# A transformer layer with sparse attention: compression blocks added by VectorE, output weights multiplied as plain float32

## The diff under test

The copies into `kcs` and the additions of GpSimd go. VectorE reads the keys and values in PSUM with a stride of 16 tokens, adds the positions and writes the blocks itself, in eight instructions of 64 partitions. ScalarE takes over one copy of queries. The four output units are no longer split: TensorE multiplies the raw float32 weights with the merged rows, which ScalarE copies once in float32. ScalarE splits up0 to up3, and VectorE up0 to up2, where they split output units before. The loads of the output units are queued ahead of those of the residual rows (`xres`) and of the rows of the layer norms (`ln`). Two buffers for high parts take units from up0 on, not from out2 on, and ten short matmuls in front of the FFN become three of float32.

```diff
-           + [(186, LATE + 2, LAST, LATE)] + [(at, U["out2"], LAST, U["out0"]) for at in (123, 139)])
+           + [(186, LATE + 2, LAST, LATE)] + [(at, U["up0"], LAST, U["out0"]) for at in (123, 139)])
+WHOLE = [n for n, (name, _, _) in enumerate(UNITS) if name.startswith("out")]
+SPLIT = [n for n in range(len(UNITS)) if n not in WHOLE]
...
+    def block_tokens(kind, g, parity):
+        rows = wide((KC_BANK, VC_BANK)[kind])[g * HEAD_DIM:(g + 1) * HEAD_DIM, :]
+        return bass.AP(tensor=rows.tensor, offset=rows.offset + parity,
+                       ap=[list(rows.ap[0]), [2, CT], [CMP_STRIDE, CB - 1]])
...
# loads
-        for n in range(U["kb"], LATE + 4):
+        for n in range(U["kb"], U["up0"]):
             load_unit(n)
         sp.wait_ge(row_max, SEGS)
...
-        for n in range(LATE + 4, len(UNITS)):
+        for n in range(U["up0"], len(UNITS)):
             load_unit(n)
...
# GpSimd
-        pool.wait_ge(pos_in, 16)
-        for kind in range(2):
-            ...
-                    pool.tensor_tensor(cx_raw[kind][:, tiles, g * CB:(g + 1) * CB - 1],
-                                       seq[:, 0, :, late:late + CB - 1],
-                                       pos_t[:, kind, tiles].unsqueeze(2).to_broadcast([P, CT // 2, CB - 1]),
-                                       ALU.add).then_inc(cx_ready, 1)
...
# ScalarE
-        for name in ("kb", "q0", "q1"):
-            split(U[name])
-        act.wait_ge(unit_done, U["kb"])
-        for g in range(KV):
-            rows = slice(g * HEAD_DIM, (g + 1) * HEAD_DIM)
-            act.activation(kcs[g][0:HEAD_DIM, :], wide(KC_BANK)[rows, :], ACT.Copy).then_inc(kc_staged, 1)
-            act.activation(kcs[g][HEAD_DIM:P, 0:SEQ - 1], wide(KC_BANK)[rows, 1:SEQ], ACT.Copy).then_inc(kc_staged, 1)
-        for name in ("q2", "q3"):
+        for name in ("kb", "q0", "q1", "q2", "q3"):
             split(U[name])
...
-        for name in ("v1", "cmp_w1_0"):
-            split(U[name])
+        split(U["v1"])
+        act.wait_ge(unit_done, U["q3"] + 1)
+        act.activation(q_rows[:, 1, :], ps[:, Q_BANK[1], :], ACT.Copy).then_inc(q_copied[1], 1)
+        blocks_high(0)
+        split(U["cmp_w1_0"])
...
-        split(U["out0"])
-        split(U["out1"])
         act.wait_ge(exp_warm, 1)
         act.activation(warm[:, :], eps[:, :], ACT.Sqrt).then_inc(sqrt_warm, 1)
         for half in range(2):
             act.wait_ge(merged_turned, half + 1)
-            act.activation(turned_hi[:, half * HT:(half + 1) * HT, :],
-                           ps[:, MT_BANK + half, :].rearrange("p (t q) -> p t q", t=HT), ACT.Copy).then_inc(mt_hi_ready, 1)
-            split(U[f"out{half + 2}"])
-        for name in ("up0", "up1", "up2"):
+            act.activation(turned[:, half * HT:(half + 1) * HT, :],
+                           ps[:, MT_BANK + half, :].rearrange("p (t q) -> p t q", t=HT), ACT.Copy).then_inc(mt_ready, 1)
+        for name in ("up0", "up1", "up2", "up3"):
             split(U[name])
...
-            if q >= 2:
-                split_half(U["up3"], q - 2)
...
# VectorE
+        def blocks(kind):
+            dve.wait_ge(pos_in, 16)
+            dve.wait_ge(edge_ready, kind + 1)
+            for g in range(KV):
+                for parity in range(2):
+                    rows = slice(parity * HEAD_DIM, (parity + 1) * HEAD_DIM)
+                    dve.tensor_tensor(cx_raw[kind][rows, :, g * CB:(g + 1) * CB - 1], block_tokens(kind, g, parity),
+                                      pos_t[rows, kind, :].unsqueeze(2).to_broadcast([HEAD_DIM, CT, CB - 1]),
+                                      ALU.add).then_inc(cx_ready, 1)
...
-        for name in ("q0", "q1"):
+        for name in ("q0", "q1", "q2", "q3"):
             split(U[name])
-
         dve.wait_ge(unit_done, U["kb"])
-        for g in range(KV):
-            rows = slice(g * HEAD_DIM, (g + 1) * HEAD_DIM)
-            dve.tensor_copy(kcs[KV + g][0:HEAD_DIM, :], wide(VC_BANK)[rows, :]).then_inc(vc_staged, 1)
-            dve.tensor_copy(kcs[KV + g][HEAD_DIM:P, 0:SEQ - 1], wide(VC_BANK)[rows, 1:SEQ]).then_inc(vc_staged, 1)
-        for name in ("q2", "q3", "v0"):
-            split(U[name])
+        blocks(0)
+        split(U["v0"])
         keys_low("swa", KB_BANK)
         split(U["v1"])
-        dve.wait_ge(unit_done, U["q3"] + 1)
-        dve.tensor_copy(q_rows[:, 1, :], ps[:, Q_BANK[1], :]).then_inc(q_copied[1], 1)
+        blocks(1)
+        blocks_low(0)
         split(U["cmp_w1_0"])
...
-        merge(0)
-        split_half(U["out0"], 0)
-        merged_low(0)
-        ...
-        for name in ("out3", "up0"):
+        for half in range(2):
+            merge(half)
+        for name in ("up0", "up1", "up2"):
             split(U[name])
...
-        split(U["up1"])
-        split(U["up2"])
...
# TensorE
+        def out_product(k, parts):
+            n, t = U["out0"] + k // 2, k % 2
+            whole_ready(n)
+            for i in parts:
+                done = pe.matmul(sum_part(i), turned[:, k, :], raw_of(n)[:, t, SUM_PARTS[i]], start=k == 0, stop=k == KT - 1)
+            return done
...
-        for _ in range(10):
-            pe.matmul(ps[:, UP_BANK[1], :], turned_hi[:, 0, :], turned_hi[:, 0:HT, :].rearrange("p t q -> p (t q)"),
+        for _ in range(3):
+            pe.matmul(ps[:, UP_BANK[1], :], turned[:, 0, :], turned[:, 0:HT, :].rearrange("p t q -> p (t q)"),
                       start=True, stop=True)
```

More of the change, by code:

```diff
@@ L104, with ring @@
 HI_RING = ([(43 + 8 * i, 0, LAST, 0) for i in range(3)] + [(169 + 8 * i, 0, U["q3"], 0) for i in range(2)]
-           + [(186, LATE + 2, LAST, LATE)] + [(at, U["out2"], LAST, U["out0"]) for at in (123, 139)])
-def ring(places):
-    slots, before, uses, holder, count = [], [], [], {}, {}
-    for n in range(len(UNITS)):
+           + [(186, LATE + 2, LAST, LATE)] + [(at, U["up0"], LAST, U["out0"]) for at in (123, 139)])
+WHOLE = [n for n, (name, _, _) in enumerate(UNITS) if name.startswith("out")]
+SPLIT = [n for n in range(len(UNITS)) if n not in WHOLE]
+def ring(places, members):
+    slots, before, uses, holder, count = {}, {}, {}, {}, {}
+    for n in members:
         usable = [s for s, place in enumerate(places) if place[1] <= n <= place[2]]
         slot = min(usable, key=lambda s: (holder.get(s, -1), s))
-        slots.append(slot)
-        before.append(holder.get(slot))
-        uses.append(count.get(slot, 0))
+        slots[n] = slot
+        before[n] = holder.get(slot)
+        uses[n] = count.get(slot, 0)
         holder[slot] = n
-        count[slot] = uses[-1] + 1
+        count[slot] = uses[n] + 1
     return slots, before, uses
 def low_parts(n, half):
-    return 2 * n + half + 1
-RAW_SLOT, RAW_BEFORE, RAW_USE = ring(RAW_RING)
-HI_SLOT, HI_BEFORE, _ = ring(HI_RING)
+    return 2 * SPLIT.index(n) + half + 1
+RAW_SLOT, RAW_BEFORE, RAW_USE = ring(RAW_RING, range(len(UNITS)))
+HI_SLOT, HI_BEFORE, _ = ring(HI_RING, SPLIT)
 def attention_units():
@@ L162 @@
 SPLIT0 = U["cmp_w1_1"]
-BESIDE = [(n, half) for n in range(SPLIT0, U["out0"]) for half in range(2)]
+BESIDE = [(n, half) for n in SPLIT if SPLIT0 <= n < U["out0"] for half in range(2)]
 CLOSING = {u["block0"] + len(u["blocks"]) - 1: u for u in ATT if u["closes"]}
@@ L346, in layer @@
     v_cmp = sb("v_cmp", 185, [CB, KV, 2 * HEAD_DIM], F32R)
-    kcs = [sb(f"kcs{i}", 147 + 4 * i, [P, SEQ]) for i in range(2 * KV)]
     cx_raw = [sb(f"cx_raw{i}", 131 + 8 * i, [P, CT, KV * CB]) for i in range(2)]
@@ L369, in layer @@
     side_b = sb("side_b", 151, [P, D_MODEL])
+    turned = sb("turned", 165, [P, KT, P])
     turned_hi = sb("turned_hi", 165, [P, KT, P], F32R)
@@ L423, in layer @@
     t_cmp_ready = sem("t_cmp_ready")
-    kc_staged = sem("kc_staged")
-    vc_staged = sem("vc_staged")
     cx_ready = sem("cx_ready")
@@ L471, in layer @@
     merged_turned = sem("merged_turned")
-    mt_hi_ready = sem("mt_hi_ready")
-    mt_lo_ready = sem("mt_lo_ready")
+    mt_ready = sem("mt_ready")
     sum_part_done = sem("sum_part_done")
@@ L502, in unit, with raw_of @@
         return buffers[slots[n]][:, 0:tiles * cols].rearrange("p (t c) -> p t c", t=tiles)
+    def raw_of(n):
+        return unit(w_raw, RAW_SLOT, n)
+    def block_tokens(kind, g, parity):
+        rows = wide((KC_BANK, VC_BANK)[kind])[g * HEAD_DIM:(g + 1) * HEAD_DIM, :]
+        return bass.AP(tensor=rows.tensor, offset=rows.offset + parity,
+                       ap=[list(rows.ap[0]), [2, CT], [CMP_STRIDE, CB - 1]])
     def hi_of(n):
@@ L624, in _ @@
         pool.tensor_copy(xol[:, :, :], xl[:, :, OWN:SEQ]).then_inc(own_copied, 1)
-        pool.wait_ge(pos_in, 16)
-        for kind in range(2):
[L629 to L632, removed]
-            for g in range(KV):
-                seq = kcs[KV * kind + g][:, :].rearrange("p (c t two) -> p two t c", t=CT // 2, two=2)
-                for late in range(2):
-                    tiles = slice(late * CT // 2, (late + 1) * CT // 2)
```

(42 more changed lines are left out.)

## The program it belongs to

```python
def compress_blocks(blocks, pos, w1, w2):     # blocks: 63 windows of 32 tokens, one every 16 tokens
    h = jax.nn.gelu(jnp.einsum('bclgd,ldf->bcgf', blocks + pos[:, None, :], w1))
    return jnp.einsum('bcgf,fd->bcgd', h, w2)

# hybrid_mixer: q, k, v of two attentions from u @ w_in
    k_cmp = compress_blocks(kc[:, idx], pos_k, w1k, w2k)
    v_cmp = compress_blocks(vc[:, idx], pos_v, w1v, w2v)
    ...                                       # compressed, selected and window attention, y_a and y_b
    merged = jax.nn.sigmoid(gate_a) * y_a + jax.nn.sigmoid(gate_b) * y_b
    return merged @ w_out

# reference, depth 1
    h = layer_norm(alpha * h + mix, ln1_g[l], ln1_b[l])
    ff = jnp.square(jax.nn.relu(h @ w_up[l])) @ w_down[l]
    h = layer_norm(alpha * h + ff, ln2_g[l], ln2_b[l])
```

## The kernel as it stood

| what | value |
|---|---|
| time, median of 3 runs (lowest to highest) | 317.73 us (316.69 to 327.22) |
| the profiled execution's own time; span of its slowest core | 315.61 us; 313.7 us |
| busy over the span: TensorE, VectorE, ScalarE, GpSimd | 293.2, 260.8, 223.0, 61.3 us |
| TensorE busy from 32 to 55 us; from 55 to 110 us | 17.93 of 23 us; 54.91 of 55 us |
| TensorE busy from 187 to 208 us; from 208 to 226 us | 19.36 of 21 us; 15.02 of 18 us |
| bytes a core reads; rate from 187 to 208 us | 70.57 MB; 332 GB/s |

### Its profile

How to read it: one execution, slowest core, us unless ns; L and a number is a source line. 1 busy time by engine, 2 the same in 40 slices (tenths; PEclk the granted TensorE clock), 3 DMA queues, 4 the chain that set the end, 5 groups by cost and what they waited for, 6 DMA issues and landing times.

```text
span 313.7 us, 4397 instructions; the slowest of 8 cores (312.0 to 313.7 us)
## 1 busy us (share of the span) xinstructions
PE 293.2 (93%) x1581; PEld 246.0 (78%) x1581; DVE 260.8 (83%) x380; ACT 223.0 (71%) x340; POOL 61.3 (20%) x63
## 2 busy tenths in 40 slices
PE   7899975999999999999999999987999999999991
PEld 3688844999998887788887786765788888888891
DVE  2478999477986979999997999998999889889486
ACT  3565992195777698989689995925969779779430
POOL 4003297017011410793353000000000000000000
PEclk9999999899999999999999999997999999999997
DMA  7999798022794068403038999999999999999001
GB/s 140 313 326 334 247 294 258 7 67 73 217 330 187 0 181 297 195 0 136 0 134 262 252 361 336 338 337 335 337 345 332 345 341 334 337 338 338 28 2 67
DMA packets 12134, 71.39 MB, mean 228 GB/s; under 512 B 1424, under 2 KB 1696, under 8 KB 4944
## 3 DMA queue, kind: packets, MB, share of 16 engines
q1 hardware_dynamic: 11808, 70.36, 67.8%
q0 software_dynamic: 304, 0.74, 1.0%
HBM read 70.57 MB, written 0.52 MB: 227 GB/s over the span
## 4 chain that ended last, share of the span: by engine, by line
PE 68%; DVE 21%; DMA 5%; issue 2%; ACT 2%; POOL 1%; SPq 0%; DVEq 0%
PE ps L1246 50%; DVE w_lo L941 12%; PE ps L1435 4%; PE ps L1287 4%; PE ps L1422 4%; PE ps L1407 4%; DMA w_raw<-w_q 3%; DMA x_raw<-x_t 2%; DVE pt_lo L1077 1%; PE ps L1616 1%; DVE k_slc L949 1%; DVE kcs L995 1%; DVE kcs L994 1%; ACT k_slc L706 1%; DVE stats L1174 1%
## 5 line engine op out<-in xcount | busy, mean ns | idle before, releaser
L941 DVE TENSOR_TENSOR w_lo<-w_raw,w_hi 128x1024 fp32r<-128x1024 f32 (+3 forms) x130 | 149.3, 1196 | 12.3 <-ACT w_hi L699 11.6
L699 ACT ACTIVATE w_hi<-w_raw 128x1024 fp32r<-128x1024 f32 (+3 forms) x130 | 120.9, 986 | 10.1 <-DMA w_raw<-w_q 3.0
L1246 PE MATMUL ps<-w_hi,turned_hi 128*128 128x512 f32 (+1 forms) x88 | 33.4, 394 | 2.7 <-DVE w_lo L941 2.5
L1246 PE MATMUL ps<-w_lo,turned_hi 128*128 128x512 f32 (+1 forms) x88 | 32.1, 380 | 0.0
L1246 PE MATMUL ps<-w_hi,turned_lo 128*128 128x512 f32 (+1 forms) x88 | 32.0, 378 | 0.0
L1077 DVE TENSOR_TENSOR pt_lo<-ps,pt_hi 128x512 fp32r<-128x512 f32 (+1 forms) x32 | 21.2, 684 | 3.6 <-ACT pt_hi L805 3.4
L1246 PEld LDWEIGHTS ps<-w_hi,turned_hi 128*128 128x128 f32 x88 | 16.6, 192 | 7.0 <-issue 3.0
L1246 PE MATMUL ps<-w_hi,u_hi 128*128 128x256 f32 (+1 forms) x96 | 21.7, 321 | 0.2 <-DVE u_lo L1215 0.2
L1246 PE MATMUL ps<-w_lo,u_hi 128*128 128x256 f32 (+1 forms) x96 | 21.5, 319 | 0.0
L1246 PE MATMUL ps<-w_hi,u_lo 128*128 128x256 f32 (+1 forms) x96 | 21.5, 318 | 0.0
L1246 PE MATMUL ps<-w_hi,xh 128*128 128x256 f32 (+3 forms) x56 | 19.1, 341 | 2.4 <-DVE w_lo L941 2.4
(11 more groups left out here) (200 smaller groups left out, 651.3 us busy)
## 6 DMA issues: line engine op xcount, KB each, us to landing
w_raw<-w_up SPq DMA_DIRECT2D x16, 1024.0 KB, 22.4
w_raw<-w_down SPq DMA_DIRECT2D x16, 1024.0 KB, 23.5
w_raw<-w_gate SPq DMA_DIRECT2D x8, 1024.0 KB, 7.3
w_raw<-w_q SPq DMA_DIRECT2D x4, 1024.0 KB, 8.4
w_raw<-w_cmp_w SPq DMA_DIRECT2D x4, 1024.0 KB, 6.4
w_raw<-w_branch SPq DMA_DIRECT2D x4, 1024.0 KB, 5.7
w_raw<-w_out SPq DMA_DIRECT2D x4, 1024.0 KB, 13.7
x_raw<-x_t SPq DMA_DIRECT2D x7, 512.0 KB, 12.2
```

The lines of the kernel that those rows point to most:

```text
L699: act.activation(hi_of(n)[:, tiles], unit(w_raw, RAW_SLOT, n)[:, tiles], ACT.Copy).then_inc(w_hi_ready, 1)
L941: dve.tensor_tensor(lo_of(n)[:, tiles], unit(w_raw, RAW_SLOT, n)[:, tiles], hi_of(n)[:, tiles], ALU.subtract).then_inc(w_lo_ready, 1)
L1246: done = pe.matmul(to, stat, moving[columns], start=first and n == 0, stop=last and n == 2)
```

## Timing with the edit

Run time went up by 0.82%.

The changed kernel took 319.17 us (median of 20 runs, 317.75 to 320.44); the kernel before took 316.94 us in 20 runs beside it. The ratio is 1.0082, with a 95% interval of 1.0066 to 1.0098: slower by 0.8%. The prediction was 311.8 us, in a range of 307.5 to 317.0.

A forecast was written before the change was run, and what follows sets the result against it. The prediction took VectorE feeding TensorE as the bound in both changed places. From 317.7 us it took 4.4 us before 55 us and a net 1.5 us behind the merge, giving 311.8 us, likely range 307.5 to 317.0.

The forecast's parts named there:

- The step that failed: Before the first layer norm: late up2 and norm rows queued behind output weights start the norm 2 to 3.5 us later.
- The prediction's slower case: Norm rows push up2 and up3 back 8 us more, VectorE and ScalarE wait before the norm: 321 us; slower had chance 0.06.
- the likeliest outcome by the prediction: Whole kernel: a time within 2% of the kernel before, chance 0.51.
- the shorter backlog of splits: Behind the layer norm: 11.35 us of weight splits become three units, about 6.8 us, so 4.5 us less.
- The first half: Between 34 and 55 us: VectorE's splits speed up without GpSimd's adds, some 5.6 us back, net gain about 4.4 us.
- a wait for the last query unit: In the 34 to 55 us stretch: the last query unit must land before its split, charged with 1.2 us.
- a half split: VectorE, 34 to 55 us: ten halves take 11.35 us where GpSimd is silent, so six should take about 6.8.
- a block add: VectorE, 34 to 55 us: four adds of about 1.2 us each take the place of its four copies.
- The plain float32 matmuls: TensorE's output product: 8,192 columns cost 14.1 us, not 11.1, mostly hidden behind the waits for splits that go.

## Afterwards

### Why the prediction was wrong

**The main cause.** The change queued the loads of the residual and norm rows behind the output weights, so the first weights of the FFN (units up0, up1 and up2) landed late; VectorE and ScalarE, which split these units ahead of the first layer norm, stood waiting for them. On the slowest core up0 landed at 200.2 us and up2 at 206.2, VectorE was idle for 10.6 us, and the layer norm's first sum came at 209.5 us, against 203.3 before. With the old order of loads alone put back, the rest of the change took 309.65 us, 2.3% under the kernel before, where the whole change is 0.8% over it. With the new order alone put into the kernel before, that kernel took 321.32 us, 1.5% more.

**The step that failed** is the size of this delay. The prediction named it: up2 landed at 202.2 us already, the norm rows now queue behind all output weights, VectorE takes up2 ahead of the norm. It charged 2 to 3.5 us, without working the figure out. Measured from VectorE's first product after the attention's branches, the way to the layer norm's first sum grew from 17.2 to 25.5 us, 8.3 us on the slowest cores; as that product came 2.1 us earlier, the sum came 6.2 us later. What the charge left out is that the DMA would run short of work. From 170 to 180 us it ran at a share of 0.52 and 201 GB/s (before 0.99 and 249): in both kernels the output units wait for their buffers, and the last of them was issued at 178.7 us (before at 180.7), but now the rows, which wait for nothing by then, stood behind it instead of moving in the meantime. From 160 to 190 us the changed kernel moved 6.2 MB, the kernel before 7.5 MB and the one with the old order 8.5 MB (rates times stretches); at some 340 GB/s the 1.2 MB short of the kernel before are some 3.6 us, an estimate close to the 3.9 us by which up2 landed later (206.2 against 202.2). The Trainium skill says in "DMA: Bandwidth & Descriptors", section "Queues, rings and completion order", that on each DMA engine descriptors are consumed in ring order; the trace agrees, since the norm rows, issued from 179.5 us on, had landed by 197.4 us, and the up units, issued from 183.1 us on, landed from 200.2 us on.

The prediction's slower case, with a chance of 0.06, had this very wait of VectorE and ScalarE in front of the norm, with up2 another 8 us late and 321 us in all. That the time stayed within 2% of the kernel before, the likeliest outcome by the prediction, is no merit of its sum: the time went up and not down, by the mechanism of the slower case.

**A cost left out.** The prediction gave TensorE's idle time no price beyond its length. TensorE was idle for 8.0 us before the FFN, and its granted clock averaged 0.65 of full speed from 214 to 224 us. Split passes of 512 columns followed each other every 0.43 us at first and every 0.23 us from 221 us on; for eleven of them that makes some 2.2 us. With the old order of loads the clock was 1.00 in that stretch on all eight cores, and from the layer norm's first sum to that of the last norm took 96.3 us and not 98.9. So the changed kernel lost 2.6 us again of the 4.5 us that the shorter backlog of splits gives when the loads are on time (100.8 us before); 4.5 us is also what the prediction had for it.

**The first half was right in its mechanism and too large in its size.** The prediction had VectorE's splits speed up once GpSimd no longer adds beside them, charged 1.2 us for a wait for the last query unit, and came to 4.4 us. In the changed kernel the stage ended 2.1 us earlier on the slowest cores of the two traces and 3.0 us earlier in the mean of eight (181.8 against 184.8 at VectorE's first product after the branches). Put alone into the kernel before, the blocks made this 3.7 us in the mean, and that kernel took 313.21 us, 0.81% less. Each term was near: 1.18 us for a half split, where 1.14 was counted (it was 2.06 beside GpSimd's adds), and 1.23 us for a block add. What varied is the wait for the last query unit: 4.7 us on the changed kernel's slowest core, 0 to 2.7 us on the others, 1.3 us in the mean. So 1.2 us was right for the mean and too small for the core that sets the time; what else keeps the mean under 4.4 us was not traced. The Trainium skill calls the port pair that VectorE and GpSimd share an exclusive lock ("SBUF — State Buffer", section "SBUF: two separate sides"); the six halves of 12.37 us beside GpSimd and of 1.18 us each without it are in line with that, but no run here shows the lock itself.

**The plain float32 matmuls were priced right and cost next to nothing here.** 14.1 us were forecast from two small matmuls; the trace shows 3.60 and 10.49 us. With half of them left out TensorE only waited longer (14.3 us), the norm's first sum stayed at 209.3 us, and the ratio to the kernel before went from 1.0082 to 1.0054, some 0.9 us of the 7 saved. The Trainium skill says that true float32 takes four passes through the array ("FP8 and Floating Point Precision", section "TensorE Precision Notes"); 0.88 us for 512 columns against 0.23 us for a split pass, 3.8 times as much, agree.

**The backlog of splits shrank as forecast,** from 11.35 to 6.89 us behind the layer norm, but what stood in it moved in front of the norm, where it waited for loads. Putting up1 to up3 back behind the norm, with the new order of loads, gained 1.05% against the changed kernel, about a third of the 3.1% that the old order gives.

### What to carry to other kernels

A change that drops compute may still move loads, and a line that only widens a range in the loading loop is a change of its own: work out for each load when its buffer comes free and what stands behind it in the same queue, and put small loads that wait for nothing ahead of large ones that wait for a buffer. Before work is pulled ahead of a serial step, compare the landing time of its data in the trace with the time at which the step could start; an engine that works in program order will stand there for it.

### What the runs showed of the hardware

- The granted clock fell after TensorE's idle time. In the changed kernel TensorE waited 8.0 us; the clock was 0.50 of full speed, the lower of its two levels (1.2 and 2.4 GHz), from 212 to 220 us, and single passes of 512 columns show 0.63 us in the records where they show 0.39 later. With the old order of loads TensorE's waits at that place were 0.80 us at most, and from 214 to 224 us the clock was 1.00 on all eight cores.
- The rows of the norm, 512 KB each and copied to all partitions, take the DMA longer than weights do: from 180 to 190 us, when they moved beside the last output unit, the DMA was 0.90 busy but moved 201 GB/s, where weights alone give 329 to 354.
- VectorE reads PSUM with a stride of 16 elements at no visible cost: 64x1008 elements with an add take 1.23 us, the plain copy of 64x1024 before took 1.21.
